# Rotary rotation inside the Hyena stage, and another order of the expert passes

## The diff under test

The rotation leaves attention and goes into Hyena. Its matmuls stand between the first half's spectrum and the second's, in banks 6 and 5 of PSUM. VectorE's four rotations stand in two pairs, one between the products of the two halves, one between the last two products; semaphores take the place of two barriers, on all four engines. The temporary of the rotation moves to another place of the work buffer. Layer 0's late modulation arithmetic moves from attention's end to Hyena's start, since it reads bank 5. In the expert layer the three fullest sorted experts go to passes 2, 4 and 6 (counted from 0), and the other four to passes 1, 3, 5 and 7; before, the four fullest stood at 1, 3, 5 and 7 and the other three between them.

```diff
@@ -235,7 +235,7 @@
         SC_BUFS, SC_BANKS = 3, (0, 1, 6)
         sc, at = carve(after_proj, SC_BUFS, N_TOK)
         pT, at = carve(at, 2, N_TOK)
-        rot, at = carve(at, 4, SEQ)
+        rot = first_turn.rearrange("p (a n) -> p a n", a=4)
         st, at = carve(at, SC_BUFS, 8)
         sqb, at = carve(at, 2, N_TOK)
         unit, at = carve(at, 2, N_TOK)
@@ -344,7 +344,6 @@
             ]
 
         ROW_LOADS, FILTER_LOADS = 14, 6
-        HY_PHASES = 1
         HY_INV = (4, 7)
         FILTER_PE, FILTER_DVE, FILTER_ACT = 5, 5, 4
 
@@ -374,6 +373,7 @@
         hy_turned, ut_copied, x1_copied = sem("hy_turned"), sem("ut_copied"), sem("x1_copied")
         freq_ready, prod_ready = sem("freq_ready"), sem("prod_ready")
         inv_ready, ut_ready = sem("inv_ready"), sem("ut_ready")
+        rot_ready, rot_done = sem("rot_ready"), sem("rot_done")
         sq_ready, sum_ready = sem("sq_ready"), sem("sum_ready")
         unit_ready, unit_used = sem("unit_ready"), sem("unit_used")
         ln_ready = sem("ln_ready")
@@ -964,6 +964,12 @@
                 if layer == 0:
                     fold(first_part, MOD_GROUPS - MOD_FIRST, 0)
                 spectrum(0, 0)
+                for i in range(4):
+                    if i == 2 and layer == 0:
+                        pe.wait_ge(mod_final, 2)
+                    src = qT[:, i, SEQ:N_TOK] if i < SW_TILES else kT[:, SEQ:N_TOK]
+                    T.matmul(ps[6 - i // 2][:, i % 2 * SEQ:(i % 2 + 1) * SEQ], con[:, K_ROT:K_ROT + P], src,
+                             start=True, stop=True).then_inc(rot_ready, 1)
                 spectrum(0, 1)
                 inverse(0, 0)
                 inverse(0, 1)
@@ -974,12 +980,6 @@
                 link.end_phase()
 
             def attention(layer):
-                for i in range(4):
-                    src = qT[:, i, SEQ:N_TOK] if i < SW_TILES else kT[:, SEQ:N_TOK]
-                    T.matmul(ps[i // 2][:, i % 2 * SEQ:(i % 2 + 1) * SEQ], con[:, K_ROT:K_ROT + P], src,
-                             start=True, stop=True)
-                link.end_phase()
-                link.end_phase()
                 base, todo = ATT_BASE[layer], jobs(layer)
 
                 def scores(n):
@@ -2230,10 +2228,21 @@
                     ve.wait_ge(dve_chain, done)
                     ve.wait_ge(prod_ready, hy_no(layer, b, order))
 
+                def rotate(i):
+                    x_ = qT[:, i, SEQ:N_TOK] if i < SW_TILES else kT[:, SEQ:N_TOK]
+                    ve.wait_ge(rot_ready, 4 * layer + i // 2 * 2 + 2)
+                    V.tensor_tensor(rot[:, i, :], ps[6 - i // 2][:, i % 2 * SEQ:(i % 2 + 1) * SEQ], con[:, K_SIN:K_SIN + SEQ], ALU.mult)
+                    tt(x_, x_, con[:, K_COS:K_COS + SEQ], ALU.mult)
+                    V.tensor_tensor(x_, x_, rot[:, i, :], ALU.add).then_inc(rot_done, 1)
+
                 for b in range(2):
                     ve.wait_ge(hy_turned, hy_no(layer, b))
                     V.tensor_copy(x1t[:, :, hy_cols(lo, b)], pair_of(ps[2 * b + 1], w)).then_inc(x1_copied, 1)
+                if layer == 0:
+                    late_mod()
                 products(0, 0)
+                rotate(0)
+                rotate(1)
                 products(0, 1)
                 for b in range(2):
                     ve.wait_ge(inv_ready, hy_no(layer, b, 0))
@@ -2243,6 +2252,9 @@
                 products(1, 0)
                 products(1, 1)
                 for b in range(2):
+                    if b:
+                        rotate(2)
+                        rotate(3)
                     ve.wait_ge(inv_ready, hy_no(layer, b, 1))
                     n, st_ = len(hy_members(lo, b)), 1 if lo else b
                     i, seg_ = b if lo else 0, slice(st_ * SEQ, (st_ + 1) * SEQ)
@@ -2252,13 +2264,6 @@
                 link.end_phase()
 
             def attention(layer):
-                link.end_phase()
-                for i in range(4):
-                    x_ = qT[:, i, SEQ:N_TOK] if i < SW_TILES else kT[:, SEQ:N_TOK]
-                    tt(rot[:, i, :], ps[i // 2][:, i % 2 * SEQ:(i % 2 + 1) * SEQ], con[:, K_SIN:K_SIN + SEQ], ALU.mult)
-                    tt(x_, x_, con[:, K_COS:K_COS + SEQ], ALU.mult)
-                    tt(x_, x_, rot[:, i, :], ALU.add)
-                link.end_phase()
                 base, todo = ATT_BASE[layer], jobs(layer)
 
                 def bufs(n):
@@ -2312,8 +2317,6 @@
                         outputs(it - 3)
                     if it % 2 == 1 and 3 <= it and (it - 3) // 2 < 2 * PAIRS:
                         to_unit((it - 3) // 2)
-                if layer == 0:
-                    late_mod()
                 link.end_phase()
 
             def gate_inputs(layer):
@@ -2640,9 +2643,9 @@
                     link(V.max(top_key, key))
                     V.tensor_tensor_scan(incl8[:, :], ones[:, 0:8], over8[:, :], 0.0, ALU.mult, ALU.add)
                     link(V.max_index(keyi[:, :], top_key, key))
-                    n_big, others = N_EXPERTS // 2, N_EXPERTS - 1
-                    V.tensor_copy(rank[:, 0:others:2], keyi[:, 1:1 + n_big])
-                    link(V.tensor_copy(rank[:, 1:others:2], keyi[:, 1 + n_big:N_EXPERTS]))
+                    n_big, others = N_EXPERTS // 2 - 1, N_EXPERTS - 1
+                    V.tensor_copy(rank[:, 1:others:2], keyi[:, 1:1 + n_big])
+                    link(V.tensor_copy(rank[:, 0:others:2], keyi[:, 1 + n_big:N_EXPERTS]))
                     V.tensor_tensor(hot8[:, 0:others, :], rank[:, 0:others].unsqueeze(2).to_broadcast([P, others, 8]),
                                     iota.unsqueeze(1).to_broadcast([P, others, 8]), ALU.is_equal)
                     nth = con[:, K_IOTA + 1:K_IOTA + 1 + EXTRA].unsqueeze(2).to_broadcast([P, EXTRA, 8])
@@ -2815,10 +2818,6 @@
                 last_layer = layer == N_LAYERS - 1
                 po.wait_ge(mod_final, 2 * layer + 1)
                 modulated(0, 0, 2 * layer)
-                for _ in range(HY_PHASES):
-                    link.end_phase()
-
-                link.end_phase()
                 link.end_phase()
                 for i in range(2 * PAIRS):
                     if i >= 2:
```

## What the kernel has to compute

```python
px = split_columns(hx @ w_in[layer])
dn_o_c, dn_o_x = delta_bidirectional(dn_c_in, dn_x_in)          # gated DeltaNet
hy_x = hyena_stream(px[4], hy_conv_w[layer], spectrum, hy_skip[layer])
sw_q_x = axial_rope(px[5].reshape(B, L, SW_Q_HEADS, SW_HEAD_DIM), row, col)
sw_k_x = axial_rope(px[6].reshape(B, L, SW_KV_HEADS, SW_HEAD_DIM), row, col)
sw_x = window_attention_latent(sw_q_x, sw_k_x, sw_v_x, sw_k_c, sw_v_c, sw_sink[layer])
x = x + mod_x[2] * (concatenate([dn_x, hy_x, sw_x]) @ w_out[layer])
# layer 0: dense SwiGLU; layer 1: eight experts, each token goes to two
out = zeros_like(h)
for e in range(8):
    out = out + gate[..., e:e + 1] * swiglu(h, w_gate[e], w_up[e], w_down[e])
```

## The kernel as it stood

| what | value |
|---|---|
| median of three runs | 2390.22 us |
| the profiled execution: its own time, its span | 2402.63 us, 2400.8 us |
| TensorE, VectorE busy share | 92%, 34% |
| Hyena ends, first scores start, layer 0 | 256.96 us, 264.68 us |
| Hyena ends, first scores start, layer 1 | 1153.94 us, 1161.66 us |
| granted TensorE clock, 277 to 281 us | 1.00 |
| pass 0 (narrow), 1405.0 to 1499.5 us | 94.5 us, 362 GB/s |
| passes 1 (wide) and 2 (narrow), 1499.5 to 1780.8 us | 281.3 us, 316 GB/s |
| passes 3 (wide) and 4 (narrow), 1780.8 to 2053.6 us | 272.8 us, 323 GB/s |
| passes 5, 6 and 7 (narrow) | 108.1 us, 108.1 us, 105.2 us, at 407, 407 and 371 GB/s |

### One profiled run, no edit

One profiled execution on the slowest core, in us unless ns is written; L12 is line 12 of the kernel. 1 busy time (PEld: TensorE's weight loads), 2 busy tenths in 40 slices (PEclk: granted clock), 3 DMA queues, 4 the chain that ended last, 5 costly groups with the idle time before them and its releaser, 6 DMA issues.

```text
span 2400.8 us, 37965 instructions
## 1 busy us (share of the span) xinstructions
PE 2203.7 (92%) x15957; PEld 1344.0 (56%) x15958; DVE 820.1 (34%) x1626; ACT 295.5 (12%) x636; POOL 119.1 (5%) x138
## 2 busy tenths in 40 slices
PE   6999889999999999999889989999999999888885
PEld 4445568734444444447578843999369963332323
DVE  2798555523556554443645330100110010101101
ACT  2010341120000000211411110000010000000001
POOL 0000112121000000100122100000000000000000
PEclk8999989999999999999988989999999999999998
DMA  9456000024434343233000189967898769999994
GB/s 355 154 170 167 1 2 4 3 71 159 136 119 168 109 158 111 88 85 109 0 3 4 59 317 405 369 231 292 313 405 346 273 221 405 409 406 410 406 409 186
DMA packets 198916, 482.30 MB, mean 201 GB/s; under 512 B 34369, under 2 KB 87832, under 8 KB 198377
## 3 DMA queue, kind: packets, MB, share of 16 engines
q1 hardware_dynamic: 197737, 477.11, 53.9%
q0 software_dynamic: 1024, 2.89, 0.4%
HBM read 478.88 MB, written 1.05 MB: 200 GB/s over the span
## 4 chain that ended last, share of the span: by engine, by line
PE 36%; DMA 6%; SPq 5%; DVE 2%; issue 2%; ACT 1%; PEldq 0%; DVEq 0%; PEld 0%; POOL 0%; ACTq 0%
PE bank L1506 9%; PE bank L1497 8%; PE bank L1585 5%; SPq L633 5%; DMA work<-in_moe_w_down 4%; PE bank L1568 3%; PE bank L1477 2%; PE bank L1102 2%; DMA qz<-in_moe_w_gate 1%; PE bank L1337 1%; PE bank L1114 1%; DMA ring<-in_moe_w_down 1%; DMA ring<-in_moe_w_gate 1%; PE bank L1637 1%; PE bank L992 0%
## 5 line engine op out<-in xcount | busy, mean ns | idle before, releaser
L1348 PE MATMUL bank<-hT,ring 128*128 128x512 f32 x704 | 307.1, 597 | 4.0 <-ACT hT L1722 3.4
L1396 PE MATMUL bank<-hT,ring 128*128 128x512 f32 (+1 forms) x704 | 263.6, 535 | 0.0
L1348 PEld LDWEIGHTS bank<-hT,ring 128*128 128x128 f32 x704 | 134.5, 192 | 175.1 <-issue 172.4
L1396 PEld LDWEIGHTS bank<-hT,ring 128*128 128x128 f32 x704 | 133.3, 190 | 127.4 <-issue 122.6
L1497 PE MATMUL bank<-ring,work 128*64 128x512 f32 (+1 forms) x768 | 144.7, 524 | 19.8 <-DVE xT L2701 6.6
L2680 DVE TENSOR_TENSOR work<-work,bank 128x512 f32<-128x512 f32 (+1 forms) x24 | 14.9, 620 | 424.0 <-PE bank L1497 424.0
L1358 PE MATMUL bank<-work,ring 128*128 128x512 f32 x352 | 152.7, 592 | 0.0
L1506 PE MATMUL bank<-work,ring 128*128 128x144 f32 x832 | 110.6, 289 | 5.3 <-issue 5.2
L1497 PEld LDWEIGHTS bank<-ring,work 128*64 128x64 f32 x768 | 54.5, 139 | 106.5 <-issue 79.8
L1358 PEld LDWEIGHTS bank<-work,ring 128*128 128x128 f32 x352 | 66.9, 190 | 84.2 <-issue 68.6
L1506 PEld LDWEIGHTS bank<-work,ring 128*128 128x128 f32 x832 | 106.3, 192 | 6.1 <-issue 6.1
(11 more groups left out here) (364 smaller groups left out, 2689.5 us busy)
## 6 DMA issues: line engine op xcount, KB each, us to landing
ring<-in_moe_w_down SPq DMA_DIRECT2D x128, 512.0 KB, 14.1
ring<-in_moe_w_gate SPq DMA_DIRECT2D x112, 512.0 KB, 13.4
ring<-in_w_mod SPq DMA_DIRECT2D x96, 512.0 KB, 5.9
ring<-in_moe_w_up SPq DMA_DIRECT2D x96, 512.0 KB, 13.5
work<-in_moe_w_up SPq DMA_DIRECT2D x96, 512.0 KB, 14.3
qz<-in_moe_w_gate SPq DMA_DIRECT2D x80, 512.0 KB, 13.4
work<-in_moe_w_down SPq DMA_DIRECT2D x64, 512.0 KB, 13.9
ring<-in_w_in SPq DMA_DIRECT2D x38, 512.0 KB, 4.7
```

The costliest lines, as they stand in the source:

```text
L1348: last = T.matmul(ps[2 * ft + which][:, lo:N_TOK], wide(sg + which)[:, k, ft * P:(ft + 1) * P], hT[:, k, lo:N_TOK], start=(k == 0), stop=( ...
L1396: last = T.matmul(ps[n % 4][:, t0:N_TOK], wide(s)[:, k, half * P:(half + 1) * P], hT[:, k, t0:N_TOK], start=(k == 0), stop=(k == KT - 1))
```

## A guess before measuring

TensorE and VectorE handing work to each other bound both layers; in the expert layer, weight transfers bound narrow passes and TensorE wide ones. Gains of 5.2 + 3.6 + 4.4 = 13.2 us gave 2377 us, range 2370 to 2387.

## Measured

Run time went down by 1.0%.

The kernel after takes 2372.73 us (median of 9 runs, 2358.64 to 2378.17), the kernel before 2391.96 us on the same chip (9 runs, 2387.26 to 2397.77). The ratio taken over these runs is 0.9898 with a 95% interval of 0.9883 to 0.9914: of 2391.96 us that is 24.4 us less, between 20.6 and 28.0 us. The two medians by themselves lie 19.2 us apart. The forecast was 13.2 us.

What follows compares the result with a forecast made beforehand.

Steps and rivals of the forecast that it cites:

- The order: Expert layer: sorting the passes nearly neutral; only two sorted passes are wide, and at most a microsecond or two is hidden.
- the first entry into the wide form: Expert passes: the first wide entry cost 5.2 us of "issue", which moves with that pass.
- The wait at attention's head: Attention's head, both layers: 7.63 us each go; after costs inside Hyena, net gains of 5.2 and 3.6 us.
- the modulation arithmetic: Attention's end: this arithmetic leaves it, a gain of 0.5 us counted in layer 0's net.
- The cost ahead of the second half's products: Hyena: rotation matmuls and two rotations delay the second products by 2.9 us in layer 0, 2.8 us in layer 1.
- The overhang beside the last inverse of layer 1: Hyena, layer 1: the other two rotations (2.76 us) outlast the shorter last inverse by about 1.2 us.
- the rotation's own length: Hyena, VectorE: each of the four rotations is three operations and takes 1.38 us.
- The clock: Attention, both layers: without the idle gap the clock stays up; first two softmax steps some 2.2 us sooner per layer.
- The way to slower: Expert layer: both wide passes stall TensorE on weights some 15 us each, giving 2407 us; chance of slower 0.05.

## Afterwards

### Why the prediction was wrong

The main cause of the measured outcome is the rotation in Hyena: with it alone the kernel took 15.1 us less (ratio 0.9937, interval 0.9918 to 0.9956) of the 24.4 us (0.9898) and, in a second series, 21.1 us (0.9912) of the whole change. The order of the passes alone brought the other 6.0 us (0.9975, 0.9961 to 0.9990). Both parts were measured by kernels that carry one half of the change each. The forecast was 13.2 us, and the step that failed was the one on the order.

- **The order, forecast "nearly neutral", at most a microsecond or two: failed.** A narrow pass is one over at most 64 tokens, any other is wide; pass 0 is narrow. The forecast put TensorE's 5.2 us of waiting down to the first entry into the wide form, and so had it move with the first wide pass. The runs put it at the first return to the top of the loop of passes. TensorE waited 4.97 to 5.27 us ahead of pass 1 in all eight profiles, in the four where that pass was narrow and the form had just run, and in the four where it was wide. Ahead of the first wide pass in the kernel after, on code that had never run, its next record followed within 0.1 us. In a narrow pass the weights set the time, 108.0 us at 407 GB/s with 89 us of TensorE work, and the wait costs nothing; in a wide pass TensorE sets the time, and it is paid in full. Behind the wait the clock was one half for some microseconds, which is paid or hidden with it: the first 512 matmul records of the first wide pass took 64.56 us before and 62.98 after. That is 5.2 + 1.6 = 6.8 us of the 7.6 us by which the passes shortened (876.9 to 878.3 us in the profiles with pass 1 wide, 869.1 to 870.2 with it narrow). With the wide passes moved back by one place more they took 869.1 us: only pass 1 matters.
- **The wait at attention's head, forecast net 5.2 and 3.6 us with 0.5 us for the modulation arithmetic among it: right in kind, too small by 1.9 us without that 0.5.** The 7.63 us of matmuls and idle time at the head went, and part of it came back inside Hyena. The stage up to the first scores went from 41.29 to 35.91 us in layer 0 and from 26.86 to 22.08 in layer 1, and repeats within 0.02 us in each kernel: 5.4 and 4.8 us, without the 0.5 us, which lies further on. Two terms were mis-sized. The cost ahead of the second half's products was forecast as 2.9 and 2.8 us, a figure whose working isn't given (1.99 us of matmuls and 2.76 us of two rotations make 4.75 if nothing overlaps); it was 2.26 us in both layers, two rotations of VectorE, beside which the matmuls took no time of their own. The overhang beside the last inverse of layer 1 was forecast as 1.2 us and was 0.59. Behind both stands the rotation's own length: it was taken as 1.38 us, three operations each followed by a wait; moved, it took 1.13 us.
- **The clock, forecast 2.2 us per layer: right in kind, uneven in size.** From the first scores to attention's end layer 0 took 63.8 to 63.9 us with the old rotation and 60.8 to 62.2 with the new one; layer 1 took 44.7 to 46.6 and 41.9 to 43.2. In the mean that is 2.1 us in layer 0, of which 0.5 us is the moved arithmetic, and 2.4 us in layer 1, where one profile (46.6 us, with the new order alone) lies 1.8 us above the other three. With the gap filled by matmuls and no wait taken away, layer 1 gained 2.9 us and layer 0 lost 8.5 us; there the clock was at one half for some 24 us, a little later than before, where it had been so for some 10 us. The Trainium skill, TensorE: Matmul & The Clock Gate, in "What's actually happening", says that the low clock is the default and that activity releases it. By that rule, layer 1 agrees (0.50 behind 5.64 us of idling, 1.00 behind a filled gap); layer 0's fall behind the filled gap shows that keeping one gap busy was not enough here.
- **The delta rule of layer 0, not in the forecast.** It took 137.0 to 139.4 us in four profiles with the old rotation and nothing in the gap (138.0 with the gap filled), and 135.2 to 135.9 in three with the new one, about 3 us less. Its work did not change: TensorE ran the same 3681 records, busy 125.3 to 127.3 us with the old rotation and 123.5 to 124.4 with the new one, in the mean 2.6 us less, so most of the gain lies in the matmuls themselves. That fits a clock which is low for less of the time (0.90 to 0.92 against 0.92 in the mean; one hundredth of 138 us is an estimated 1.4 us). Why the clock falls less there with the rotation moved was not tested.
- **The way to slower, wide passes stalled on weights: did not come.** A wide pass followed a narrow one in both orders, and the pairs took 272 to 274 us wherever they stood behind pass 1.

Added up over the means of the profiles, without the kernel with the filled gap except in the passes: 10.2 us at the heads, 2.1 and 2.4 us in the rest of attention, 3.1 in layer 0's delta rule, 7.6 in the passes, 25.4 us in all, against a measured 24.4 and 21.1 (medians 19.2 and 19.9 us apart). Against the forecast that is 7.6 us more from the order, 3.1 from the delta rule, 1.9 from the heads, and 0.4 less from the rest of attention (4.5 against 4.4 for the clock and 0.5 for the arithmetic). The profiled execution after was 44 us shorter than that of before, but layer 1's delta rule (136.35 us, 141.92 in a second profile of the same kernel) and the wait ahead of the final transposes (4.3 us, 10.6 in the second) gave some 12 us of that, which did not repeat.

### What to carry to other kernels

A wait that comes once costs what the engine in whose time it falls is worth there: placed under a stretch that transfers hold, 5 us and the half clock behind them disappear. Before an idle time is put down to the code behind it, look for its other occurrences; it may belong to the jump and not to the target. A gain read from one pair of traces is to be checked against a second pair, stage by stage: here 10 us repeated to 0.02 us and 12 us did not repeat at all.
